# The five norms of a two-layer decoder step: sums on 32 partitions, roots of a quarter of the tokens per partition group

### What is the reference?

```python
def rms_norm(x, g):
    xf = x.astype(jnp.float32)
    y = xf * lax.rsqrt(jnp.mean(xf * xf, axis=-1, keepdims=True) + NORM_EPS)
    return (y * g.astype(jnp.float32)).astype(x.dtype)

def conv_mixer(...):                      # layer 1
    a = h @ conv_w_pw1 + conv_b_pw1
    u = a[..., :D_MODEL] * jax.nn.sigmoid(a[..., D_MODEL:])
    ...                                   # depthwise conv, 31 taps -> c
    mu = jnp.mean(cf, axis=-1, keepdims=True)
    var = jnp.mean(jnp.square(cf - mu), axis=-1, keepdims=True)
    ln = (cf - mu) * lax.rsqrt(var + NORM_EPS) * g + b
    y = jax.nn.silu(ln) @ conv_w_pw2

for l in range(DEPTH):
    h = rms_norm(x, norm_mix_g[l])
    ...                                   # even_mixer for l = 0, conv_mixer for l = 1
    x = x + m
    x = x + peer(rms_norm(x, norm_ffn_g[l]), ...)
```

### What was edited?

The sum of squares is formed on 32 partitions for each quarter of the tokens (136), with four matmuls whose results lie under one another, so the root and the reciprocal are of 128x136. Four more matmuls spread the factor over all partitions into PSUM, and VectorE multiplies by it from there. In norms 1 and 3 VectorE adds the squares of blocks 0 to 6 as they come, between the residual additions, and the tensor engine sums the added block and block 7 only, behind the last tile. A root of one element is taken earlier on ScalarE at three places (start, before the LayerNorm, behind it) and at the start of norm 2. In norm 0 the first two weight tiles are rounded behind the root. Norm 2's sums start as soon as their bank is free. VectorE's low parts come one block earlier in the order. GpSimd's low parts of the third and fourth pw1 tile wait for norm 2's last low part. ScalarE makes two in place of three of eight one-hot columns in the last six groups of each layer, VectorE the rest. The mean of the LayerNorm is subtracted straight from PSUM.

```diff
@@ -32,6 +32,7 @@
 NP, NS, SB, ST = 512, 32, 8, 4
 NT = NP + NS
 HALF = NT // 2
+QUAD = NT // 4
 NTILE = 5
 ROWS = [128, 128, 128, 128, 32]
 EPS = 1e-6
@@ -119,6 +120,7 @@
 SEL_ORDER = DENSE + LONE
 EXP_BEFORE = {5: 0}
 ACT_OH = 3
+ACT_OF = [ACT_OH if _g < ND // 8 - 6 else ACT_OH - 1 for _g in range(ND // 8)]
 LISTS_AT = 13
 SUM_LAG = 3
 SEL_AT = {1: (0, 1, 2, 3), 3: (4,), 5: (5,), 6: (6,), 7: (7,), 9: (8, 9, 10), 11: (11,)}
@@ -636,7 +643,11 @@
 
             return (CONV_PE[d // CW], d % CW) if d < CW * len(CONV_PE) else (CONV_SPLIT, d - CW * len(CONV_PE))
 
-        SUMS = [PA[0], PB[0], PA[0], PB[0]]
+        SUMS = [PB[0], PB[0], PA[0], PB[0]]
+
+        def quarter(pair, g):
+
+            return pair[:, g // 2, (g % 2) * QUAD:(g % 2 + 1) * QUAD]
         def unit_bank(e):
 
             if e == 1:
@@ -658,18 +669,43 @@
             def norm(n):
 
                 if n == 2:
-                    pe.wait_ge(s_ya, KC + 1)
+                    pe.wait_ge(s_ya, 3)
                 for k in range(KC):
                     norm_sum(n, k)
+                norm_spread(n)
+
+            def quarter_sums(out, src, first, last):
+
+                for g in range(4):
+                    m = T.matmul(out[32 * g:32 * g + 32, 0, 0:QUAD], ones[:, 0:32], src[:, g * QUAD:(g + 1) * QUAD],
+                                 start=first, stop=last)
+                return m
+
+            def spread(out, factor):
+
+                for g in range(4):
+                    m = T.matmul(quarter(out, g), ident[:, 32 * g:32 * g + 1].to_broadcast([P, P]), factor,
+                                 start=True, stop=True)
+                return m
 
             def norm_sum(n, k):
 
                 pe.wait_ge(s_sq, 8 * n + k + 1)
-                for a in range(2):
-                    m = T.matmul(SUMS[n][:, a, 0:HALF], ones, HF[n][:, k, a * HALF:(a + 1) * HALF],
-                                 start=(k == 0), stop=(k == KC - 1))
+                m = quarter_sums(SUMS[n], HF[n][:, k, :], k == 0, k == KC - 1)
                 if k == KC - 1:
                     m.then_inc(s_sum, 1)
+
+            def norm_added(n):
+
+                pe.wait_ge(s_sqa, (KC - 2) * (n // 2 + 1))
+                quarter_sums(SUMS[n], HF[n][:, 0, :], True, False)
+                norm_sum(n, KC - 1)
+                norm_spread(n)
+
+            def norm_spread(n):
+
+                pe.wait_ge(s_rec, n + 1)
+                spread(SUMS[n], root[:, 0:QUAD]).then_inc(s_bc, 1)
 
             def proj(t, first=False, event=None):
 
@@ -1037,10 +1073,7 @@
                 if i >= 2:
                     pe.wait_ge(s_res, i - 1)
                 proj(T_OUT + i, i == 0, "mix")
-                if i >= SUM_LAG:
-                    norm_sum(1, i - SUM_LAG)
-            for k in range(KC - SUM_LAG, KC):
-                norm_sum(1, k)
+            norm_added(1)
             retrieval(0)
             lone_tokens(0)
             experts(0)
@@ -1078,18 +1111,15 @@
             m.then_inc(s_ms, 1)
             for k in range(KC):
                 pe.wait_ge(s_csq, k + 1)
-                for a in range(2):
-                    m = T.matmul(PB[1][:, a, 0:HALF], ones, hf_conv[:, k, a * HALF:(a + 1) * HALF],
-                                 start=(k == 0), stop=(k == KC - 1))
+                m = quarter_sums(PB[1], hf_conv[:, k, :], k == 0, k == KC - 1)
             m.then_inc(s_vs, 1)
+            pe.wait_ge(s_crr, 1)
+            spread(PB[1], root[:, 0:QUAD]).then_inc(s_cbc, 1)
             for i in range(KC):
                 if i >= 2:
                     pe.wait_ge(s_res, 8 + i - 1)
                 proj(T_PW2 + i, i == 0, "ln")
-                if i >= SUM_LAG:
-                    norm_sum(3, i - SUM_LAG)
-            for k in range(KC - SUM_LAG, KC):
-                norm_sum(3, k)
+            norm_added(3)
             retrieval(1)
             lone_tokens(1)
             experts(1)
@@ -1107,8 +1137,13 @@
                     act.wait_ge(s_used, SLOT_BEFORE[t] + 1)
                 A.activation(ring_hi[:, ring_slot(t), :], raw[b][:], ACT.Copy).then_inc(s_hi, 1)
 
+            def load_roots():
+
+                A.activation(small[:, 63:64], eps, ACT.Sqrt)
+
             def norm(n, tiles=()):
                 if n == 2:
+                    load_roots()
                     act.wait_ge(s_yt, KC + 1)
                 for k in range(KC if n else 0):
                     wait_x(act, n, k)
@@ -1116,8 +1151,12 @@
                     if n in (1, 3) and k % 2 and k // 2 < len(tiles):
                         hi(tiles[k // 2])
                 act.wait_ge(s_sum, n + 1)
-                A.activation(tok2(root[:, :]), both(SUMS[n]), ACT.Sqrt, bias=eps, scale=1.0 / D)\
+                A.activation(root[:, 0:QUAD], SUMS[n][:, 0, 0:QUAD], ACT.Sqrt, bias=eps, scale=1.0 / D)\
                     .then_inc(s_root, 1)
+                if n == 0:
+                    for t in tiles:
+                        hi(t)
+                    act.dma_start(mc[:], mconsts).then_inc(s_mc, 16)
                 if n == 2:
                     for t in tiles:
                         hi(t)
@@ -1157,12 +1196,12 @@
                     act.wait_ge(s_gm, e - 1)
                 if e:
                     act.wait_ge(s_oha, e)
-                for j in range(ACT_OH):
+                for j in range(ACT_OF[16 * n + q]):
                     c = 8 * q + j
                     ch.done(A.activation(dist[:, j, :], iota, ACT.Abs, scale=-1.0,
                                          bias=slT[:, n % 2, 0, c:c + 1]))
                 ch.sync()
-                for j in range(ACT_OH):
+                for j in range(ACT_OF[16 * n + q]):
                     c = 8 * q + j
                     m = A.activation(oh1[:, e % 2, j, :], dist[:, j, :], ACT.Relu,
                                      scale=slT[:, n % 2, 3, c:c + 1], bias=slT[:, n % 2, 2, c:c + 1])
@@ -1294,15 +1333,13 @@
                 act.dma_start(xt[:, k, :], xT[k * P:(k + 1) * P, :]).then_inc(s_x[k], 16)
             act.dma_start(par[:], params).then_inc(s_par, 16)
             act.wait_ge(s_eps, 1)
+            load_roots()
             for k in range(KC):
                 act.wait_ge(s_x[k], 16)
                 A.activation(HF[0][:, k, :], xt[:, k, :], ACT.Square).then_inc(s_sq, 1)
-            act.dma_start(mc[:], mconsts).then_inc(s_mc, 16)
+            norm(0, range(T_IN, T_IN + IN_LOOK))
             act.dma_start(kwin_s[:, 0:WIN - ST, :], kvcache_n[0, :, ST:WIN, :]).then_inc(s_out, 16)
             act.dma_start(vwin_s[:, 0:WIN - ST, :], kvcache_n[1, :, ST:WIN, :]).then_inc(s_out, 16)
-            for t in range(IN_LOOK):
-                hi(t)
-            norm(0)
             for m in range(N_IN):
                 if m + IN_LOOK < N_IN:
                     hi(m + IN_LOOK)
@@ -1504,7 +1542,7 @@
                 act.wait_ge(s_cen, k + 1)
                 A.activation(hf_conv[:, k, :], cv[:, k, :], ACT.Square).then_inc(s_csq, 1)
             act.wait_ge(s_vs, 1)
-            A.activation(tok2(root[:, :]), both(PB[1]), ACT.Sqrt, bias=eps, scale=1.0 / D).then_inc(s_cr, 1)
+            A.activation(root[:, 0:QUAD], PB[1][:, 0, 0:QUAD], ACT.Sqrt, bias=eps, scale=1.0 / D).then_inc(s_cr, 1)
             for k in range(KC):
                 act.wait_ge(s_ln, k + 1)
                 A.activation(cv[:, k, :], cv[:, k, :], ACT.Silu, bias=pc("lnb", k)).then_inc(s_si, 1)
@@ -1532,13 +1571,14 @@
             def norm(n):
 
                 dve.wait_ge(s_root, n + 1)
-                ch.step(V.reciprocal(root[:, :], root[:, :]))
-                for k in range(KC + 2):
+                V.reciprocal(root[:, 0:QUAD], root[:, 0:QUAD]).then_inc(s_rec, 1)
+                dve.wait_ge(s_bc, n + 1)
+                for k in range(KC + 1):
                     if k < KC:
-                        V.scalar_tensor_tensor(out=HF[n][:, k, :], in0=xt[:, k, :], scalar=pc(GN[n], k),
-                                               in1=root[:, :], op0=ALU.mult, op1=ALU.mult).then_inc(s_hf, 1)
-                    if k >= 2:
-                        lo_parts([HF[n][:, k - 2, :]], f"n{n}", k - 2)
+                        V.scalar_tensor_tensor(out=tok2(HF[n][:, k, :]), in0=tok2(xt[:, k, :]), scalar=pc(GN[n], k),
+                                               in1=both(SUMS[n]), op0=ALU.mult, op1=ALU.mult).then_inc(s_hf, 1)
+                    if k >= 1:
+                        lo_parts([HF[n][:, k - 1, :]], f"n{n}", k - 1)
 
             def lo_parts(src, event, k0=0):
                 for k, a in enumerate(src):
@@ -1757,7 +1797,7 @@
                 V.tensor_tensor(oh2[:, e % 2, :, :], iota.unsqueeze(1).to_broadcast([P, 8, P]),
                                 slT[:, n % 2, 1, 8 * q:8 * q + 8].unsqueeze(2).to_broadcast([P, 8, P]),
                                 ALU.is_equal)
-                for j in range(ACT_OH, 8):
+                for j in range(ACT_OF[16 * n + q], 8):
                     c = 8 * q + j
```

(31 more changed lines are left out.)

### What does the profiler show before the change?

How to read it: one execution, slowest core, us unless ns; L and a number is a source line. 1 busy time by engine, 2 the same in 40 slices (tenths; PEclk the granted TensorE clock), 3 DMA queues, 4 the chain that set the end, 5 groups by cost and what they waited for, 6 DMA issues and landing times.

```text
span 3295.4 us, 48953 instructions
## 1 busy us (share of the span) xinstructions
PE 3166.6 (96%) x18217; PEld 2888.5 (88%) x18217; DVE 2683.4 (81%) x5383; ACT 1400.8 (43%) x2317; POOL 1215.7 (37%) x778
## 2 busy tenths in 40 slices
PE   8999999999999999999989989999999999999999
PEld 7888898999888888888879478999988888888888
DVE  6756389988888888888859937999878888888887
ACT  4753225887333333333333242288843333333332
POOL 2222322000555555555542032300035545555554
PEclk9997999999999999999999989999999999999999
DMA  3112223656999999999941422345599999999997
GB/s 128 57 58 68 86 82 96 214 206 231 380 380 361 369 358 368 359 368 359 367 138 56 14 84 71 97 155 209 208 329 381 367 361 367 356 371 356 371 357 262
DMA packets 425212, 807.82 MB, mean 245 GB/s; under 512 B 234176, under 2 KB 259328, under 8 KB 421504
## 3 DMA queue, kind: packets, MB, share of 16 engines
q1 hardware_dynamic: 317920, 444.73, 40.2%
q0 software_dynamic: 94560, 344.45, 28.1%
q10 hardware_dynamic: 12496, 15.51, 2.3%
HBM read 729.52 MB, written 76.08 MB: 244 GB/s over the span
## 4 chain that ended last, share of the span: by engine, by line
PE 79%; DVE 15%; DMA 2%; ACT 2%; issue 1%; POOL 0%; ACTq 0%; DVEq 0%; SPq 0%
PE bank L947 31%; PE bank L935 28%; PE bank L682 10%; PE bank L912 5%; DVE cv L2127 4%; DMA raw<-in_stream 1%; DVE oh L1762 1%; PE bank L824 1%; PE bank L869 1%; PE bank L669 1%; DVE oh L1757 1%; PE bank L840 1%; DVE hl L1546 0%; DVE eidx L1641 0%; DVE root L1535 0%
## 5 line engine op out<-in xcount | busy, mean ns | idle before, releaser
L935 PE MATMUL bank<-hh,ring 128*128 128x384 f32 x4096 | 1088.4, 339 | 0.0
L947 PE MATMUL bank<-ring,wh 128*128 128x512 f32 x3072 | 828.4, 391 | 4.1 <-DVE wl L1789 4.1
L2184 POOL DMA_INDIRECT rows<-in_utab,gidx x320 | 449.0, 1403 | 963.7 <-DVE gidx L1703 572.4
L1771 DVE TENSOR_TENSOR ring<-raw,ring 128x1024 fp32r<-128x1024 f32 x494 | 602.5, 1223 | 229.3 <-ACT ring L1108 228.8
L935 PEld LDWEIGHTS bank<-hh,ring 128*128 128x128 f32 x4096 | 744.5, 189 | 6.5 <-issue 0.4
L1108 ACT ACTIVATE ring<-raw 128x1024 fp32r<-128x1024 f32 x598 | 623.8, 1052 | 232.4 <-DMA raw<-in_stream 83.1
L935 PE MATMUL bank<-hl,ring 128*128 128x384 f32 x2048 | 687.4, 336 | 0.0
L947 PEld LDWEIGHTS bank<-ring,wh 128*128 128x128 f32 x3072 | 574.3, 188 | 115.8 <-DVE ring L1771 4.7
L2184 POOL DMA_INDIRECT rows<-in_vtab,gidx x320 | 491.5, 1536 | 368.0 <-DVE acc L1811 315.5
L682 PE MATMUL bank<-hh,ring 128*128 128x272 f32 x2752 | 492.9, 298 | 52.9 <-DVE hl L1546 46.7
L1201 ACT ACTIVATE ga<-bank 128x384 f32<-128x384 f32 x256 | 124.2, 485 | 941.8 <-PE bank L935 940.2
(11 more groups left out here) (321 smaller groups left out, 2887.3 us busy)
## 6 DMA issues: line engine op xcount, KB each, us to landing
raw<-in_stream SPq DMA_DIRECT2D x342, 512.0 KB, 5.4
raw<-in_vtab SPq DMA_DIRECT2D x256, 512.0 KB, 6.8
gt<-gate_matrix SPq DMA_DIRECT2D x256, 192.0 KB, 8.7
gate_matrix<-stage SPq DMA_DIRECT2D x20, 2048.0 KB, 9.9
units_ahead<-ga SPq DMA_DIRECT2D x96, 192.0 KB, 4.0
gv_rest<-units_ahead SPq DMA_DIRECT2D x64, 192.0 KB, 8.1
gate_matrix<-stage ACTq DMA_DIRECT2D x4, 2048.0 KB, 9.2
gv_first<-units_ahead SPq DMA_DIRECT2D x32, 192.0 KB, 6.8
```

Of the source, the lines that this page charges most:

```text
L935: m = T.matmul(unit_bank(e), w[:, ring_slot(t), k * P:(k + 1) * P], h[:, k, 0:ND], start=(k == 0 and i == 0), stop=(k == KC - 1 and i == 2))
L947: m = T.matmul(psum[c][:, a, :], w[:, v_n % WSLOT, c * P:(c + 1) * P], v[:, ring_slot(t), 512 * a:512 * a + 512], start=(v_n == 0 and i == ...
L1771: V.tensor_tensor(ring_lo[:, ring_slot(t), :], raw[raw_buffer(t)][:], ring_hi[:, ring_slot(t), :].bitcast(F32), ALU.subtract).then_inc(s_l ...
L2184: nc.gpsimd.indirect_dma_start(out=rows[:, g % ROW_SLOTS, :], out_offset=None, in_=vtab if is_v else utab, in_offset=bass.IndirectOffsetOn ...
```

### What were the times without the change?

| | |
|---|---|
| time, median of 3 (lowest to highest) | 3299.76 us (3299.53 to 3302.24) |
| the profiled execution's own time, its span | 3297.21 us, 3295.4 us |
| busy share PE, VectorE, ScalarE, GpSimd | 96%, 81%, 43%, 37% |
| chain that ended last, by engine | PE 79%, DVE 15%, DMA 2%, ACT 2%, issue 1% |
| PE waiting for low parts (hl, L1546) | 46.7 us in 11 waits, longest 10.8 |
| reciprocals of 128x544 (L1535, L2151) | 5, 3.55 us each, starting at 18.1, 376.1, 1699.9, 1908.1, 1976.8 |
| roots of 128x544 (L1119, L1507) | 5, 0.714 us each |
| table loads of ScalarE on the lines of the roots | 4, 1.283 us each (at 16.0, 1692.5, 1901.7, 1974.8) |
| granted TensorE clock, 335 to 372 us, 372 to 390, 1684 to 1720, 1895 to 1925 | 1.00, 0.81, 0.81, 0.71 |

### Faster or slower?

Faster: a run takes 0.87% less time than it did.

The changed kernel takes 3271.76 us (median of four runs, 3270.43 to 3274.74) against 3301.0 us: a ratio of 0.9913, 95% interval 0.9895 to 0.993. Timed once more beside the experiments on another chip it takes 3272.96 us against 3297.2 us, 0.9929 (0.9911 to 0.9948). So the gain is 24 to 29 us. The profiled execution of the changed kernel is the slowest of its four runs, 3274.74 us, and that of before is faster than its timed runs, 3297.21 us; so the two traces are only 22.5 us apart.

A forecast was written before the change was run, and what follows sets the result against it. The prediction took the five norms' serial path (sums, root, reciprocal, scaled and split blocks) as the bound: 8.5 + 8.5 + 5 + 2.6 + 2.5 - 1.5 = 25.6 us gained, so 3274 us, range 3264 to 3284.

The forecast's parts named there:

- 1.9 us a norm: Narrow root and reciprocal at a norm: 3.0 us go, spreading brings back 0.92 and a handover about 0.2, net 1.9.
- five sums of 0.92 us: Norm 1, and norm 3 the same: five block sums between projection tiles vanish, 4.6 us gained.
- two of the four behind the last tile: Norm 1, and norm 3 the same: summing two blocks instead of four there saves 1.3 us, limited by block 7's square.
- the spreading, put at 0.92 us: Narrow norms: the spreading matmuls, 544 columns in all, cost like the sum of one block, 0.92 us.
- the 0.7 us for the low parts one block earlier: Norm 1, and norm 3 the same: low parts one block earlier give one block of matmuls, about 0.7 us.
- four quarter sums take as long as one wide sum: Matmuls priced by columns: 544 columns in all cost like one block's sum, 0.92 us.
- The mean without its copy: LayerNorm: the dropped copy of the mean gives 0.7 us, with the narrow form's 1.9 making 2.6.
- The early table load: Norm 0: about 1.0 us of its table load is gained, with the narrow form's 1.9 put at 2.5.
- The feared collision of GpSimd with VectorE's scaling: Norm 0: GpSimd, now beside VectorE's scaling, may take some of the gain, which is put at 2.5 us.
- its 7 us: Norm 2: sums some 3 us earlier, first scalings 2.2 instead of 4.02 us, root and reciprocal 1.9; counted as 5.
- one more pair now waits: Behind norm 2: next steps hang on GpSimd's 4.80 us pair and buffers; another waiting pair cuts 7 us to 5.
- The one-hots were put at 1.5 us lost: Last groups of both layers: one-hots moved to VectorE cost 0.27 us in each of twelve groups, perhaps 1.5 on the path.

### Why was the prediction right, and where its steps missed?

The forecast was 3274 us, from 3264 to 3284, and the kernel took 3271.8 us. The sum came out right because its errors cancelled, and that is luck. By the places in the two traces, norm 0 gave 4.7 us, norm 1 6.8, the one-hots of both layers 4.0, norm 2 lost 4.5, the LayerNorm gave 8.6 and norm 3 4.1: 23.7 us, where the forecast had 2.5, 8.5, -1.5, 5, 2.6 and 8.5. Only norm 1 is within a quarter of its forecast.

- **The main cause was named, its net size was not met.** The forecast said that the norms' path is serial and that nearly all that is cut from it shows. The main cause of the gain is the narrow form of the norms, and in it the narrower reciprocal: that of 128x544 takes 3.55 us and that of 128x136 takes 1.00 us, and with nothing but the five reciprocals back at 544 columns the kernel took 3289.3 us against 3273.0, 16.4 us of a gain of 24.2 beside it. Those 16.4 us are gross, as that kernel still pays for the spreading. With sums and roots wide too, and so without the spreading, it took 3290.5 us, 6.1 us less than the kernel before beside it. Net of the spreading and the handovers the forecast had 1.9 us a norm. From the start of the root to the first scaling the kernel before takes 4.3 to 4.4 us in all five norms, the changed one 2.7 in norm 1 and the LayerNorm (1.6 gained) and 3.7 to 3.8 in norms 0, 2 and 3 (0.6 gained), where the spreading takes 2.18 us at the lower clock. The rest of what the narrow norms give is in the sums (below). The Trainium skill says in "VectorE: DVE Perf Modes", First, the fixed hardware budget, that Reciprocal is an iterative divide with a repeat count of 8. By the traces 408 more columns cost 2.55 us, 6.2 ns a column, where a subtraction of 544 columns takes 0.72 us, 1.3 ns a column; so the trace agrees that it is a costly operation, at about five times a plain one.
- **Norms 1 and 3 were put at 8.5 us each; they gave 6.8 and 4.1.** From the end of the fourth tile in front to the end of the first one behind, the kernel before takes 47.95 us in both; the changed one takes 41.16 and 43.89. Three steps failed. The first is the count of sums: the forecast took five sums of 0.92 us out from between the tiles and also two of the four behind the last tile, but one of the five is one of those four, so 0.92 us was counted twice. The second is the spreading, put at 0.92 us: it takes 1.19 us in norm 1 and 2.18, at the lower clock, in norm 3, and in both the root also starts 0.36 us late behind the rounding of a weight tile on ScalarE. The third is the 0.7 us for the low parts one block earlier: the first query tile starts sooner behind the first scaling (2.4 us in place of 3.0), but it ends 12.07 us behind it in norm 1, in the kernel before 12.06, since the eight scalings and low parts on VectorE set its pace. Norm 3 has one loss more: in the second projection an addition on VectorE, waiting for its square, held back a residual, and the tensor engine waited 1.46 us.
- **The sums were priced by columns alone.** The forecast let four quarter sums take as long as one wide sum. They take 0.44 us for a block that stands alone, where the wide one takes 1.08, since the four groups of 32 output partitions are worked side by side: the records of the four matmuls overlap. In the LayerNorm this counts most: the forecast had 2.6 us, the trace shows 8.6. Of these, 5.0 lie between the first square and the root: at full width eight blocks take 10.05 us (granted clock 0.71 from 1895 to 1925 us), while narrow ones keep up with the squares (5.7 us from first square to root in place of 10.8). The mean without its copy gives 1.9, where the forecast had 0.7, since the first subtraction had also taken 1.90 us beside GpSimd in place of 0.71; root to scaling gives 1.6.
- **Norm 0 gave 4.7 us at its first tile, not 2.5.** The narrow sums end with the last square instead of a queue behind it. The early table load gives the 1.0 us that the forecast had: with it, but with sums, roots and reciprocals at full width, the root starts at 16.23 us in place of 17.30. The feared collision of GpSimd with VectorE's scaling ate it there: the first scaling took 2.54 us in place of 0.78, and the first tile starts at 24.79 us, where the kernel before had 24.69. In the changed kernel the collision is small, one low part of 1.35 us in place of 0.71. The load itself takes 1.283 us in the trace, and the Trainium skill gives about 1283 ns too ("ScalarE: Activation LUTs", What ACT_TABLE_LOAD costs).
- **Norm 2 was put at 5 us gained; the change lost 4.5 there.** Up to the first tile of the pointwise projection its 7 us were nearly right in sum (8.1), with about 2.8 from the earlier start of the sums, where it had 3, and 3.2, which it did not have, from the narrow ones (first square to last sum 11.2 us before, 8.4 with full-width sums started early, 5.2 in the changed kernel). The forecast saw that the next steps hang on GpSimd's pair of low parts and that one more pair now waits, but took the loss as 2 us. The held pair has the eight DMA issues of the convolution's state (7.1 us) and the next pair behind it on the same engine, and ScalarE's sigmoid waits in order behind the roundings of those tiles. The first pw1 tile ended 17.0 us earlier than before, the first gated product 4.3. Without the wait the kernel took 3263.4 us, 4 to 10 us less, the first gated product came 41.3 us behind the start of GpSimd's first pair in place of 50.3 to 51.0, and VectorE lost 1.7 us once to GpSimd. What the wait was to spare had gone by another part of the change: the scalings, which read the factor from PSUM now, are not slowed beside GpSimd.
- **The one-hots were put at 1.5 us lost; they gained 4.0 by the traces.** The forecast took VectorE for the later engine in the last groups, and the chain of before does run through its one-hots at 771 to 785 us. ScalarE was, from there on: three columns and the staging of a group's result take it 3.1 us without a gap. With three columns on ScalarE again the kernel took 3277.4 us, 4.4 us or more above the changed one, and the last groups took 4.4 us longer in its trace. A chain shows who came last at each step, not who would come last after the shift.

What stays open: starting norm 2's sums earlier and the low parts one block earlier were not taken back alone, so they are known by their place in the traces and not in the kernel's time. The additions on VectorE are not settled either (with the squares summed on the tensor engine between the tiles again, the kernel took 3274.6 us, 2 to 7 us more, which is within the spread between chips; its trace is 2.8 us longer in the two projections).

### What carries over to other kernels?

Where a per-token factor is computed redundantly on all partitions, put different tokens on different partition groups for the slow operations (reciprocal above all) and spread the result with matmuls: 2.9 us of root and reciprocal went for 1.2 to 2.2 us of spreading here, five times on a serial path, and the sums got faster too. Before holding an engine back to spare another, list everything that stands behind the held instruction in its order: here 1.7 us of contention was avoided, and the next stage began 8.5 to 11.4 us later (4 to 10 us of the kernel's time). And judge a gain in front of an in-order stream of weights by the first instruction of the engine that bounds the next stage, not by the first matmul.

### What did the runs show of the hardware that was not expected?

- Four fp32 matmuls with 32 output partitions each and 136 columns take 0.44 us together from the first start to the last end; the same columns at 128 output partitions take 1.08 us alone and 0.92 in a row of four. Set between two projection tiles, the narrow sum lengthens the distance of the tiles by 0.58 us, the wide one by 0.94. None of these is a factor of four.
- A longer wait in front of a few matmuls can make the matmuls themselves slower: eight records of the spreading take 1.19 to 1.37 us behind a reciprocal of 1.00 us and 2.18 to 2.20 behind one of 3.56, in norm 1 and in the LayerNorm, the granted clock being lower (LayerNorm: 0.50 from 1899 to 1906 us, against 0.93 from 1895 to 1898). In norms 0, 2 and 3 the changed kernel has them at 2.18 too.
- VectorE's 128x544 operations of 0.7 to 0.8 us that read two SBUF tensors took 1.35, 2.42 and 2.62 us when GpSimd's 128x1024 subtraction of two SBUF tensors ran beside them. Those that read one of the two from PSUM were not slowed: the residual additions took 0.72 us (six beside GpSimd in the trace of before, four in that of the changed kernel), the scalings of the changed kernel 0.77 to 0.78. Moving the factor of a norm to PSUM takes VectorE's scaling out of GpSimd's way.
